# Prompt attention of a decoder layer, with the two weight products reassociated

### Which function is being tuned?

```python
def cross_attn(hn, k, v, w_q, w_xo):
    n, t, _ = hn.shape
    q = (hn @ w_q).reshape(n, t, X_HEADS, X_HEAD_DIM)
    s = jnp.einsum("bthd,bmhd->bhtm", q, k).astype(jnp.float32) * (X_HEAD_DIM ** -0.5)
    p = jax.nn.softmax(s, axis=-1).astype(v.dtype)
    o = jnp.einsum("bhtm,bmhd->bthd", p, v).reshape(n, t, D_MODEL)
    return o @ w_xo
```

### Which lines change?

For the prompt, `(x Wq) K^T` becomes `x (Wq K^T)` and `(P V) Wxo` becomes `P (V Wxo)`, head by head: `QK` is 2048 x 256 and `VW` is 256 x 2048. The sample tokens keep the old order of products (`qs`, `k`, `vv`, `xh`, `xs`). `QK` needs the query weights with the head's features on the partitions, so they are read a second time from a transposed copy in HBM, `w_qT`, of eight more slabs; `w_q` is laid out by head and by half of its rows. The values are made transposed (`VT`), scaled by VectorE rather than ScalarE.

```diff
+    for g in range(8):
+        o += [("QK", 0, g), ("qs", 0, g)]
...
+    for t in range(8):
+        o += [("sc", 0, t), ("k", 0, 2 * t), ("k", 0, 2 * t + 1)]
+    for h in range(3):
+        n_vv = (0, 0, 3, 3, 3, 2, 2, 0)
+        o.append(("ss", h))
+        for g in range(8):
+            o += [("QK", h + 1, g), ("qs", h + 1, g)]
+            o += [("vv", h, b) for b in range(sum(n_vv[:g]), sum(n_vv[:g + 1]))]
...
+        o += [("vv", h, b) for b in range(13, 16)]
+        for nq in range(4):
+            n = 4 * nq
+            o += [("VW", h, nq, 0), ("VW", h, nq, 1), ("xh", h, nq), ("k", h + 1, n)]
+            o += [("xo", h, n), ("sc", h + 1, 2 * nq), ("xo", h, n + 1), ("k", h + 1, n + 1), ("xo", h, n + 2)]
+            o += [("sc", h + 1, 2 * nq + 1), ("k", h + 1, n + 2), ("xo", h, n + 3), ("k", h + 1, n + 3)]
...
-    o += [(("q", 0, i), "w_q", i, ("q", 0, 2 * i + 1)) for i in range(2)]
+    for i in range(2):
+        o += [(("qT", 0, i), "w_qT", i, ("QK", 0, 4 * i + 3)), (("q", 0, i), "w_q", i, ("qs", 0, 4 * i + 3))]
     for h in range(1, 4):
-        o += [(("q", h, i), "w_q", 2 * h + i, ("q", h, 2 * i + 1)) for i in range(2)]
-        o += [(("xo", h - 1, i), "w_xo", 2 * (h - 1) + i, ("xo", h - 1, 8 * i + 7)) for i in range(2)]
+        for i in range(2):
+            o += [(("qT", h, i), "w_qT", 2 * h + i, ("QK", h, 4 * i + 3)),
+                  (("q", h, i), "w_q", 2 * h + i, ("qs", h, 4 * i + 3))]
+        o += [(("xo", h - 1, i), "w_xo", 2 * (h - 1) + i, ("xh", h - 1, 2 * i + 1)) for i in range(2)]
...
+                elif kind == "QK":
+                    h, g = u[1], u[2]
+                    a = take_set(u)
+                    wb = slab(("qT", h, g // 4), 4)
+                    for i in range(2):
                         for c in range(4):
+                            m = e.matmul(a[:, 0, i * 256:(i + 1) * 256],
+                                         lhsT=wb[:, c, (2 * g + i) % 8 * P:((2 * g + i) % 8 + 1) * P],
+                                         rhs=KT[:, 4 * h + c, :], start=(c == 0), stop=(c == 3))
...
+                elif kind == "qs":
...
+                    wb = slab(("q", h, g // 4), 8)
...
+                    for k in (2 * g, 2 * g + 1):
+                        for c in range(4):
+                            m = e.matmul(q_bank[:, c * P:(c + 1) * P], lhsT=wb[:, k % 8, c * P:(c + 1) * P],
...
+                elif kind == "sc":
...
+                        m = e.matmul(o[:, (t % 2) * 256:(t % 2) * 256 + 256], lhsT=X2[:, k, t * P:(t + 1) * P],
+                                     rhs=QK[:, k, :], start=(k == 0), stop=(k == KC - 1))
...
+                elif kind == "VW":
+                    h, nq, mt = u[1], u[2], u[3]
+                    o = take_bank(u)
+                    wb = slab(("xo", h, nq // 2), 4)
+                    for c in range(4):
+                        m = e.matmul(o, lhsT=VT[:, 4 * h + c, mt * P:(mt + 1) * P],
+                                     rhs=wb[:, c, (nq % 2) * 512:(nq % 2) * 512 + 512], start=(c == 0), stop=(c == 3))
...
+                elif kind == "xh":
...
+                        for c in range(4):
+                            m = e.matmul(o[:, i * P:(i + 1) * P], lhsT=wb[:, c, col:col + P], rhs=Os[:, c, :],
+                                         start=(c == 0), stop=(c == 3))
...
+                elif kind in ("xo", "xp"):
...
+                    for mt in range(2):
+                        for hf in range(2):
+                            m = e.matmul(a[:, hf, :], lhsT=VW[:, mt, n * P:(n + 1) * P],
                                          rhs=PT[:, mt, hf * 512:(hf + 1) * 512], start=(mt == 0), stop=(mt == 1))
```

More of the change, by code:

```diff
@@ L69, in pe_order @@
             o.append(("st", 1, k - 1))
[L71 to L94, removed]
@@ L95, in pe_order @@
-    o += [("ss", 3)] + [("pv", 3, c) for c in range(4)]
+    for g in range(8):
+        o += [("QK", 0, g), ("qs", 0, g)]
+        if g == 1:
+            o.append(("st", 1, 15))
+    for t in range(8):
[6 more added lines that the diff above has]
+            o += [("vv", h, b) for b in range(sum(n_vv[:g]), sum(n_vv[:g + 1]))]
+            if g == 1:
+                o.append(("ts", h))
+            if g >= 6:
+                o.append(("tp", h, g - 6))
+        o += [("vv", h, b) for b in range(13, 16)]
[4 more added lines that the diff above has]
+            o += [("sc", h + 1, 2 * nq + 1), ("k", h + 1, n + 2), ("xo", h, n + 3), ("k", h + 1, n + 3)]
@@ L96, in pe_order @@
+    o += [("ss", 3), ("VW", 3, 0, 0), ("VW", 3, 0, 1), ("ts", 3), ("vv", 3, 0), ("VW", 3, 1, 0), ("VW", 3, 1, 1)]
+    o += [("tp", 3, 0), ("tp", 3, 1)]
     for k in range(KC):
+        if k in (2, 6):
+            o += [("VW", 3, (k + 6) // 4, mt) for mt in range(2)]
         o.append(("xp", k))
-        if k == 0:
-            o.append(("ts", 3))
         if k >= 2:
             o.append(("st", 2, k - 2))
-        if k >= 1:
-            o.append(("vv", 3, k - 1))
+        if 1 <= k < 15:
+            o.append(("vv", 3, k))
@@ L142, in act_order @@
         o += [("sg", j, 0), ("sg", j + 1, 0), ("sg", j, 1), ("sg", j + 1, 1)]
-    for k in range(KC):
[L144 to L154, removed]
+    for k in range(KC - 1):
+        o += [("sq", 1, k), ("xn", 1, k)]
+    o.append(("sq", 1, 15))
+    o.append(("rs", 1))
+    o += [("ex", 0, t) for t in range(8)]
+    for h in range(3):
+        o += [("stc", h), ("sex", h), ("tsc", h), ("tpc", h, 0), ("tpc", h, 1), ("osc", h)]
+        for nq in range(4):
+            if nq:
+                o += [("ex", h + 1, 2 * nq - 2), ("ex", h + 1, 2 * nq - 1)]
+            o += [("Ve", h, nq, 0), ("Ve", h, nq, 1)]
+        o += [("ex", h + 1, 6), ("ex", h + 1, 7)]
+    o += [("stc", 3), ("sex", 3), ("Ve", 3, 0, 0), ("tsc", 3), ("Ve", 3, 1, 0), ("tpc", 3, 0), ("tpc", 3, 1)]
+    for k in range(KC):
+        if k in (2, 6):
+            o.append(("Ve", 3, (k + 6) // 4, 0))
         o.append(("sq", 2, k))
@@ L189, in dve_order @@
             o += [(m, c) for m in ("yb", "z01", "z2", "zr", "zs", "zrs", "ya")]
+        if n in V_AFTER:
+            s = V_AFTER[n]
+            o += [("Vb", s, 0), ("Vo", s, 0), ("Vb", s, 1), ("Vo", s, 1)]
     for jj in range(8):
@@ L194, in dve_order @@
         o += [("ma", j), ("mc", j), ("mm", j), ("ma", j + 1), ("mc", j + 1), ("mm", j + 1)]
-    o += [("r1", k) for k in range(KC)] + [("rc", 1)]
-    o += [("qs",)] + [("q", 0, c) for c in range(4)]
+    o += [("r1", k) for k in range(KC)] + [("xn", 1, 15)]
+    o += [("Qe", 0, g) for g in range(8)] + [("qe", 0), ("rc", 1)]
     for p in range(4):
         o += [("mx", 0, p), ("nm", 0, p)]
[L199 to L214, removed]
+    for h in range(3):
+        o += [("smx", h), ("snm", h), ("Qe", h + 1, 0), ("sri", h), ("spn", h), ("Qe", h + 1, 1), ("ri", h), ("pn", h)]
+        o += [("Qe", h + 1, g) for g in range(2, 8)] + [("qe", h + 1)]
+        for nq in range(4):
+            n = 4 * nq
+            o += [("xsh", h, nq), ("xo", h, n), ("xo", h, n + 1), ("xo", h, n + 2)]
+            o += [("mx", h + 1, nq), ("nm", h + 1, nq), ("xo", h, n + 3)]
+    o += [("smx", 3), ("snm", 3), ("Ve", 3, 0, 1), ("sri", 3), ("spn", 3), ("ri", 3), ("pn", 3), ("Ve", 3, 1, 1)]
     for k in range(KC):
+        if k in (2, 6):
+            o.append(("Ve", 3, (k + 6) // 4, 1))
         o.append(("xp", k))
@@ L290, in set_units @@
             o.append((u, "dve", ("r1", u[1])))
[L291 to L296, removed]
+        elif n == "QK":
+            o.append((u, "dve", ("Qe", u[1], u[2])))
         elif n == "xo" or n == "xp":
+            if u == ("xp", 0):
+                o.append((("skip",), "dve", ("xo", 2, 15)))
             o.append((u, "dve", u))
@@ L304, in set_units, with bank_units @@
             o.append((u, "dve", ("ur", u[1], u[2])))
+    return o
+def bank_units():
+    o = []
+    turn = 0
+    for u in pe_order():
+        n = u[0]
+        if n == "sc" and u[2] % 2 == 0:
+            op = "act", ("ex", u[1], u[2] + 1)
+        elif n == "tp":
+            op = "act", ("tpc", u[1], u[2])
+        elif n == "VW":
+            op = "dve" if u[1] == 3 and u[3] else "act", ("Ve",) + u[1:]
+        elif n == "xh":
+            op = "dve", ("xsh", u[1], u[2])
+        else:
+            continue
+        last = n in ("VW", "tp") and u[1] == 3
+        o.append((u, (2, 5)[turn % 2] if last else (2, 5, 7)[turn % 3]) + op)
+        turn += 1
     return o
@@ L334, in build_program @@
     mk_o = dout("mk", [P, KC, P])
-    mv_o = dout("mv", [P, D])
+    mv_o = dout("mv", [P, KC, P])
     convp_o = dout("convp", [P, 8, 2])
@@ L370, in build_program @@
     set_at = {s[0]: i for i, s in enumerate(sets)}
+    banks = bank_units()
+    bank_at = {b[0]: i for i, b in enumerate(banks)}
     kv_units = [("k", 0, b) for b in range(16)]
@@ L393, in build_program @@
         H = M
-        Q = Mb[:, 0:4 * TO].rearrange("p (c t) -> p c t", c=4)
-        O = Mb[:, 4 * TO:8 * TO].rearrange("p (c t) -> p c t", c=4)
```

(207 more changed lines are left out.)

70 lines of the change are left out of this document (24 added, 46 removed).

### What did one profiled run look like?

The page is one execution under the profiler, slowest core; times in us unless marked ns, Lnnn a source line. Parts: engine busy times, 40 slices in busy tenths (PEclk is TensorE's granted clock), DMA queues, the critical chain, the costliest instruction groups (busy, mean ns, idle before and its releaser), DMA issues.

```text
span 2249.6 us, 37197 instructions; the slowest of 8 cores (2241.4 to 2249.6 us)
## 1 busy us (share of the span) xinstructions
PE 2163.4 (96%) x15739; PEld 1415.9 (63%) x15758; DVE 952.0 (42%) x1065; ACT 329.5 (15%) x488; POOL 148.8 (7%) x284
## 2 busy tenths in 40 slices
PE   5999999999999999999999999999999999999994
PEld 2666666666666666656665566776677667766783
DVE  1273433232222221125436434762386227723676
ACT  2620010100011012211113411001100110011110
POOL 0000000000000010122222000000000000000000
PEclk8999999999999999999999999999999999999996
DMA  8645555444454495489999234444344343433444
GB/s 209 143 89 96 90 105 91 88 85 89 82 94 90 82 202 141 89 138 168 171 156 153 44 57 75 76 76 75 58 78 79 70 75 74 79 61 71 76 76 169
DMA packets 51281, 226.18 MB, mean 101 GB/s; under 512 B 6192, under 2 KB 8624, under 8 KB 32304
## 3 DMA queue, kind: packets, MB, share of 16 engines
q0 software_dynamic: 40320, 189.06, 48.3%
q1 hardware_dynamic: 10800, 34.75, 4.8%
HBM read 400.63 MB, written 12.20 MB: 184 GB/s over the span
## 4 chain that ended last, share of the span: by engine, by line
PE 92%; DMA 3%; DVE 2%; ACT 1%; issue 1%; DVEq 0%; SPq 0%; ACTq 0%; POOLq 0%
PE PS L612 63%; PE PS L979 20%; DMA Z<-xT 2%; PE PS L644 2%; PE PS L730 1%; PE PS L718 1%; PE PS L768 1%; PE PS L879 1%; DVE BIG L1576 1%; DMA UW<-cv 1%; PE PS L791 1%; PE PS L805 0%; PE PS L853 0%; PE PS L843 0%; ACT UW L1018 0%
## 5 line engine op out<-in xcount | busy, mean ns | idle before, releaser
L612 PE MATMUL PS<-BIG,wbuf 128*128 128x384 bf16 (+1 forms) x3840 | 633.7, 327 | 1.2 <-ACT UW L1107 1.2
L612 PE MATMUL PS<-Z,wbuf 128*128 128x384 bf16 x3600 | 589.4, 326 | 0.0
L612 PEld LDWEIGHTS PS<-BIG,wbuf 128*128 128x128 bf16 x3840 | 375.3, 98 | 252.5 <-issue 1.4
L612 PEld LDWEIGHTS PS<-Z,wbuf 128*128 128x128 bf16 x3600 | 350.6, 98 | 230.0 <-issue 0.4
L979 PE MATMUL PS<-M,wbuf 128*128 128x288 bf16 x2048 | 261.5, 286 | 0.1
L979 PEld LDWEIGHTS PS<-M,wbuf 128*128 128x128 bf16 x2048 | 200.3, 98 | 51.1 <-issue 0.4
L612 PE MATMUL PS<-M,wbuf 128*128 128x384 bf16 x1344 | 228.6, 326 | 4.1 <-DVE BIG L1409 1.9
L1490 DVE SCALAR_TENSOR_TENSOR UW<-PS,rbc 128x1152 f32<-128x1152 f32 x64 | 86.9, 1358 | 319.4 <-PE PS L612 316.1
L979 PE MATMUL PS<-UW,wbuf 128*128 128x288 bf16 x1536 | 199.8, 286 | 0.0
L1156 ACT ACTIVATE M<-UW 128x1152 bf16<-128x1152 f32 x64 | 74.4, 1163 | 748.8 <-DVE UW L1490 748.8
L612 PEld LDWEIGHTS PS<-M,wbuf 128*128 128x128 bf16 x1344 | 127.3, 98 | 85.1 <-issue 5.9
(11 more groups left out here) (196 smaller groups left out, 1312.5 us busy)
## 6 DMA issues: line engine op xcount, KB each, us to landing
wbuf<-w_up POOLq DMA_DIRECT2D x32, 1024.0 KB, 8.1
wbuf<-w_down POOLq DMA_DIRECT2D x32, 1024.0 KB, 8.1
Z<-xT SPq DMA_DIRECT2D x16, 577.0 KB, 9.7
BIG<-xT SPq DMA_DIRECT2D x16, 576.0 KB, 6.2
y<-BIG SPq DMA_DIRECT2D x16, 576.0 KB, 5.7
wbuf<-w_cx POOLq DMA_DIRECT2D x8, 1024.0 KB, 8.8
wbuf<-w_v POOLq DMA_DIRECT2D x8, 1024.0 KB, 11.7
wbuf<-w_bu POOLq DMA_DIRECT2D x8, 1024.0 KB, 10.3
```

Of the source, the lines that this page charges most:

```text
L612: m = e.matmul(a[:, t, 0:w], lhsT=wb[:, k0 + k, col:col + P], rhs=src[:, k0 + k, t * NW:t * NW + w], start=(k == 0), stop=(k == nk - 1))
```

### How fast was the old version?

| | |
|---|---|
| median of 3 runs | 2253.74 us (lowest 2252.06) |
| profiled execution, its span (slowest core) | 2249.6 us |
| spans of the eight cores | 2241.4 to 2249.6 us |
| PE busy | 2163.4 us, 96% |
| DVE busy / ACT busy | 952.0 us, 42% / 329.5 us, 15% |
| software queue q0 | 40320 packets, 189.06 MB, 48.3% of 16 engines' span |
| hardware queue q1 | 10800 packets, 34.75 MB, 4.8% |
| HBM read | 400.63 MB |
| chain that ended last | PE 92%, DMA 3%, DVE 2% |
| weight slab of 1024 KB, issue to landing | 8.0 to 12.8 us by weight, median |

### What was predicted before the run?

The prediction took the attention's loads as the bound: eight slabs lengthen them by 53 us, of which some 27 us are left after what comes back, giving 2280 us, range 2245 to 2315.

### Faster or slower?

The edit cost 1.3% of the run time.

The changed kernel took 1.0134 of the time of the kernel before, 95% interval 1.0113 to 1.0154. Of its five executions (2282.22 to 2592.19 us, median 2372.48) three had the cores of one die at a lower clock, as one execution of the kernel before had, so the ratio and all times from here on come from the others: 2282.22 and 2283.24 us, beside 2252 us before.

The account below looks back on a forecast made before the run.

Parts of the forecast that it names:

- the return behind the last load: End of attention: some 12 us come back behind the last loads, as head 3's value and output products shrink from 35 to 23 us.
- the slab buffers: Head of each head: three slab buffers against four slabs wanted may leave the queue idle; upper-side risk, no size of its own.
- The loads were at their limit, and TensorE's saving would become waits: Attention stretch: queue packets take 97.2% of engine time; loads now bound it, TensorE's saving becomes waits for slabs, cached keys and values.
- 53 us for the eight slabs, at 6.6 us each: Attention loads: eight more slabs of 1.05 MB, 6.6 us each, lengthen the load stretch from 274 to about 327 us.
- Some 26 us of it come back: Attention: of 53 us, about 8 fill queue idle time, some 12 return behind the last loads, a few at the start.
- TensorE saves 78 us and would need only some 190 us where the loads take 327: Attention products: 295 us removed, 217 added, saving some 78; TensorE needs some 190 us against about 327 of loads.
- The other side: the engines carry it at 190 GB/s, and the time ends near 2235 us: Attention loads: engines carry 52 MB at 190 GB/s, stretch near 275 us, kernel near 2235 us; no chance of its own given.

### Why was the prediction right, and where a step missed?

The forecast was 2280 us, and the kernel took 2282 and 2283. The main cause is the one that it named: the change puts eight weight slabs of 1.05 MB into the one stretch of the kernel whose load queue was already full, so the loads took over as the limit and TensorE's saving became waiting. Shown by runs: without the second read, all products kept, the kernel took 2230 us; with the same bytes put back as loads into a tensor that nothing waits for, 2288 us; as changed, 2283. The closeness of the total is in part luck, as two of its terms came out otherwise than it put them: the return behind the last load, and the slab buffers.

Step by step:

- *The loads were at their limit, and TensorE's saving would become waits.* Right. The DMA share went from 1.00 to 1.05 between 960 and 1222 us, the rate from 160 to 167 GB/s, and TensorE's waits for slabs from nothing to 71 us.
- *53 us for the eight slabs, at 6.6 us each.* Right: 53 us between the changed kernel and the one without the second read; 58 us where only the bytes were put back, as slabs written to HBM.
- *Some 26 us of it come back: 8 in idle time of the queue, 12 behind the last load, a few at the start.* Nearly right in sum, wrong in its parts. Without the second read, so with the loads of before, the reassociated kernel is 22 us faster than the kernel before. Its queue ran without a gap from 940 us to about 1208, while that of the kernel before was nearly idle at 940 to 947 and around 990 us. Its last load of a cached value landed at 1219 us, against 1240 in the kernel before: 21 us. From that landing to the end of the attention it took 18 us instead of 20, so 2 us and not 12. (The forecast ended its count of the loads at 1222 us.) The last loads of the kernel before were issued as TensorE freed their buffers; whether head 3's shorter products brought them forward was not separated.
- *TensorE saves 78 us and would need only some 190 us where the loads take 327.* This step missed, in size. With the second read left out and most of the cached key and value bytes too, when TensorE should set the time, the kernel took 2194 us: 58 us less than before. From 940 us to its end the attention took 264 us instead of 320, with TensorE busy for 235 instead of 304 and idle for 29 instead of 16. So its busy time fell by 68 us and not 78, and its idle time, which the forecast had left as it was, grew by some 12. Beside the busy time stands the granted clock, 0.94 there against 1.00; beside the idle time stand waits of 10.8 us for cached values and 6.9 us for the copy of the sample's scores. What each of them cost was not tried. In the changed kernel itself, at a clock of 0.85 from 940 to 1290 us, TensorE's busy time there fell by only 59 us. The miss did not move the forecast, because the loads set the time.
- *Three slab buffers against four slabs may leave the queue idle.* Half right; the sum had nothing for it. With most of the cached key and value bytes taken away from both, the kernel took 2225 us with the second read and 2194 without, and in heads 1 to 3 the second query slab, issued only when the head's first slab was used up, cost TensorE waits of 8 to 9 us. But in the full queue the idle time was one gap of some 6 us, and the run with the bytes alone, which needed no buffer for them, was no faster than the changed kernel.
- *The other side: the engines carry it at 190 GB/s, and the time ends near 2235 us.* It did not happen; from 940 to 1222 us they carried 165 GB/s, though more loads were waiting.

What gave the loads away beforehand was not the wait list, where TensorE had 1.6 us of waits for DMA in the whole attention, but the queue's share of the same stretch, 97%. Taking half of that load away from the kernel before changed nothing (2251 us), while in the reassociated kernel 8.4 MB more cost 53: before the change the loads were just hidden behind TensorE.

### What carries over to other kernels?

Before trading arithmetic for a second read of weights, look at the DMA share of the stretch where the read has to land, not at its mean over the span: here the mean of the software queue was 48% and the stretch's 97%. Price the added bytes at the rate which that stretch shows, and set that sum, not TensorE's saving, against the time. A run that adds the bytes and lets nobody wait for them, and one that takes bytes away from another load, tell a full queue from a missing buffer, which leave the same waits in the trace; the time at which a late slab was issued tells the missing buffer too.

### What did the runs show of the hardware?

- Reading a weight slab costs HBM twice what lands: q0 grew by 8.39 MB (197.45 less 189.06) and the HBM read by 16.77 MB (417.40 less 400.63), since the load turns f32 into bf16. At 167 GB/s landed, a core reads an estimated 334 GB/s. The Trainium skill gives about 358 GB/s as a core's share when both cores of an HBM domain stream ("HBM Reference", Specifications (TRN2)); this estimate lies 7% below it. Whether HBM or the DMA engines are the limit here was not tried. Where the second read went to a spare tensor in HBM instead of SBUF, 158 GB/s landed in the same stretch (960 to 1222 us), at the same DMA share of 1.05.
- Waiting cost TensorE its clock as well. Before, the granted clock was 1.00 from 960 to 1222 us; with waits of 4 to 16 us for slabs it was 0.84, a mix of the levels of 2.4 and 1.2 GHz, and eight products of 256 columns took 1.87 us behind a wait of 8.60 us, against 1.03 before it. The Trainium skill describes the same pattern, a wait for DMA after which TensorE starts again at the lower clock ("TensorE: Matmul & The Clock Gate", HAM oscillation — how this bites in real kernels). The trace agrees. With neither the second read nor most of the cached bytes the clock was still 0.94 from 940 to 1204 us; what that cost was not measured apart.
- The share hardly moves once it is full, but the landing times do: with the queue's share going from 97% to 102%, a slab of the output weights went from 11.3 us between issue and landing (median) to 23.0, with the same bytes in it.
